# Norms of a decoder layer moved into the matmul loops that feed them, with one dependency key per token tile

## The chip, the cores and the metric

The kernel runs on the 8 NeuronCores of one Trainium2 chip. Every core runs the same program on its own share: half of one of the four prompts (1024 tokens, preceded by the 1024 tokens before them as history) and 4 of the 32 decode sequences (16 new tokens). No core waits for another. The metric is the device time of the slowest core, in microseconds (us).

## The reference

One decoder layer and a final norm, for prompt and decode tokens alike:

```
h   = rms_norm(x, g_mix);  z = h @ w_in
... convolution branch, dilated attention, two sigmoid gates ...
x   = x + (gate_conv * conv_out + gate_attn * attn_out) @ w_out
hf  = rms_norm(x, g_ffn)
x   = x + (silu(hf @ w_gate) * (hf @ w_up)) @ w_down
y   = rms_norm(x, g_final)
```

The model width is 2048, the hidden width of the feed-forward part 5632. `rms_norm` divides a token's 2048 values by the root of their mean square and multiplies by a gain. The outputs also hold the new convolution state and key and value buffers, which the change does not touch.

## The kernel before

Each core holds 1040 tokens at the end: eight tiles of 128 tokens and a ninth of 16. The program is written out by hand. A small scheduler (lines 85 to 146) appends each instruction to the list of its engine in the order of the source, and never moves one past another. It keeps, for each named key, the last writer and the readers, and puts a semaphore wait ahead of an instruction where a key demands it (`_wait`, line 85; `op`, line 106, whose emitting line 119 is the line of all compute instructions in the profile; `dma`, line 125, whose line 136 issues all transfers). TensorE does not wait for itself; the other engines do.

The stages that matter here, in order:

- **Gates and mix** (lines 949 to 981) computes the gated sum of both branches, transposed, into the tile `mixT` under one key of the same name. A barrier of all engines (line 998) follows.
- **Output projection** (lines 1014 to 1026): for each of 8 column blocks `jh` of `w_out` (256 columns) and each of 9 token tiles `t`, 16 matmuls into one of four PSUM banks, and one VectorE add into the residual `xacc` tile. Weights: four half buffers in W0 and W1. Blocks 4 and 5 use W0 and blocks 6 and 7 W1, so the last matmuls that read W1 are those of `jh = 7`.
- **Norm and transposes** (lines 1027 to 1033), after all 72 groups of the projection: `norm_tile` (line 343) is, on ScalarE, Square with a running sum, Ln and Exp of one value per token, and on VectorE one scalar_tensor_tensor (called STT below) over 2048 columns. The norm of tile t+1 is written ahead of the transposes of tile t, so two tiles are in flight. `transposes` (line 353) does two times 8 transposes on TensorE, into banks 4 and 5, copied out by ScalarE (first half) and VectorE (second half) into `hfT`, which is `mixT` again, under the one key.
- **Feed-forward** (lines 1041 to 1073): 11 hidden blocks of 512. W0 takes `w_gate`, W1 `w_up` and W2 `w_down`, each loaded by one transfer that GpSimd issues in that order once the last reader of its buffer is done. Per block, 4 hidden tiles by 3 token groups (347, 347 and 346 tokens): 16 gate matmuls, 16 up matmuls, a Silu on ScalarE and a multiply on VectorE. Then the down projection: 9 token tiles by 4 column blocks, 4 matmuls each, four PSUM banks in turn, and one VectorE add of 512 columns into `xacc`.
- **Final norm** (lines 1074 to 1084), after the whole down projection of the last block: per tile Square, Ln and Exp on ScalarE, STT on VectorE in place, and a 1 MB transfer to `y` that SyncE issues. All eight carry the key `y`, so each is issued only after the one before it has landed. The ninth, `ys` (16 tokens, 128 KB), has a key of its own.

Of the kernel before, what the change touches and what calls it, by code (L numbers as in the profile page):

```python
# [8 lines left out]
AF = mybir.ActivationFunctionType  # L9
ALU = mybir.AluOpType  # L10
AX = mybir.AxisListType

D = 2048
KC = 16
HID = 5632
NHS = 11
# [180 lines left out]
def build_program(stop_after=None, debug=()):  # L197
# [31 lines left out]
    y_d = dout("y", [1024, D])  # L229
    ys_d = dout("ys", [16, D])  # L230
# [8 lines left out]
    with contextlib.ExitStack() as st:  # L239
        S = Sched(nc, st)  # L240
# [3 lines left out]
        PSK = [('ps', i) for i in range(8)]  # L244
# [14 lines left out]
        def dbg(name, ap, key):  # L259
            if name not in debug:  # L260
                return
            shape = list(ap.shape)
            dt = ap.dtype
            o = dout("dbg_" + name, shape, dt)
            S.dma('sp', o, ap, reads=(list(key) if isinstance(key, (list, tuple)) and not isinstance(key[0], str) or isinstance(key, list) else [key]), writes=['dbg_' + name])
            dbg_outs[name] = o
# [13 lines left out]
        ssq = af(o, 1); o += 2  # L280
        rs = af(o, 1); o += 2
        rstd = af(o, 1); o += 2
        eps_norm = af(o, 1); o += 2
# [6 lines left out]
            W.append(ab(o, 4096)); o += 4096  # L290
        OB = o
        WK = ['W0', 'W1', 'W2']

        def vcol(row):
            return vecT[:, row:row + 1]
# [653 lines left out]
        for jh in range(8):  # L949
            if jh >= 1 and jh + 1 < 8:  # L950
                a4_load(jh + 1)
            hh = jh % 2
            wgc, wga, w2a, w2b = a4_views(hh)
            for n2 in range(2):
                n = 2 * jh + n2
                for (c0, nc_) in TGN:
                    pb_ = 4 * (it % 2)
                    q = it % 2
                    it += 1
                    wsl = slice(n2 * 128, (n2 + 1) * 128)  # L960
                    for k in range(KC):
                        S.op('pe', lambda e: e.matmul(PS[pb_][:, 0:nc_], lhsT=wgc[:, k, wsl], rhs=hT[:, k, c0:c0 + nc_], start=(k == 0), stop=(k == KC - 1)),
                             ['hT', 'W0h%d' % hh], [PSK[pb_]])
                    for k in range(KC):
                        S.op('pe', lambda e: e.matmul(PS[pb_ + 1][:, 0:nc_], lhsT=wga[:, k, wsl], rhs=hT[:, k, c0:c0 + nc_], start=(k == 0), stop=(k == KC - 1)),
                             ['hT', 'W1h%d' % hh], [PSK[pb_ + 1]])
                    for k in range(8):
                        S.op('pe', lambda e: e.matmul(PS[pb_ + 2][:, 0:nc_], lhsT=w2a[:, k, wsl], rhs=cT[:, k, c0:c0 + nc_], start=(k == 0), stop=(k == 7)),
                             ['cT', 'W2ah%d' % hh], [PSK[pb_ + 2]])
                    for k in range(4):  # L970
                        S.op('pe', lambda e: e.matmul(PS[pb_ + 3][:, 0:nc_], lhsT=w2b[:, k, wsl], rhs=oT[:, k, c0:c0 + nc_], start=(k == 0), stop=(k == 3)),
                             ['oT', 'W2bh%d' % hh], [PSK[pb_ + 3]])
                    S.op('act', lambda e: e.activation(out=sgc[q][:, 0:nc_], in_=PS[pb_][:, 0:nc_], func=AF.Sigmoid), [PSK[pb_]], ['sgc%d' % q])
                    S.op('act', lambda e: e.activation(out=sga[q][:, 0:nc_], in_=PS[pb_ + 1][:, 0:nc_], func=AF.Sigmoid), [PSK[pb_ + 1]], ['sga%d' % q])
                    S.op('dve', lambda e: e.scalar_tensor_tensor(out=t1[q][:, 0:nc_], in0=PS[pb_ + 2][:, 0:nc_], scalar=vcol(R_BPW + n), in1=sgc[q][:, 0:nc_], op0=ALU.add, op1=ALU.mult),
                         [PSK[pb_ + 2], 'sgc%d' % q, 'vecT'], ['t1%d' % q])
                    S.op('dve', lambda e: e.tensor_tensor(out=t2[q][:, 0:nc_], in0=PS[pb_ + 3][:, 0:nc_], in1=sga[q][:, 0:nc_], op=ALU.mult),
                         [PSK[pb_ + 3], 'sga%d' % q], ['t2%d' % q])
                    S.op('dve', lambda e: e.tensor_tensor(out=mixT[:, n, c0:c0 + nc_], in0=t1[q][:, 0:nc_], in1=t2[q][:, 0:nc_], op=ALU.add),
                         ['t1%d' % q, 't2%d' % q], ['mixT'])  # L980
        dbg('mixT', mixT[:, :, :], 'mixT')
        if stop_after == 'A4':
            S.barrier(('sp',))
            S.emit()
# [26 lines left out]
        TNP = [128] * 8 + [16]  # L1011
        load_gbc(1)
        it = 0
        for jh in range(8):
            if jh >= 4:
                a5_load(jh)
            ws, wkey = a5_buf(jh)
            for t in range(9):
                bk = it % 4
                it += 1  # L1020
                np_ = TNP[t]
                for k in range(KC):
                    S.op('pe', lambda e: e.matmul(PS[bk][0:np_, 0:256], lhsT=mixT[:, k, 128 * t:128 * t + np_], rhs=ws[:, k, :], start=(k == 0), stop=(k == KC - 1)),
                         ['mixT', wkey], [PSK[bk]])
                xs_ = xacc[0:np_, t, 256 * jh:256 * (jh + 1)]
                S.op('dve', lambda e: e.tensor_tensor(out=xs_, in0=PS[bk][0:np_, 0:256], in1=xs_, op=ALU.add), [PSK[bk], XK[t]], [XK[t]])
        hfT = mixT
        hb5 = [hblk5, hblk5b]
        norm_tile(xacc[:, 0, :], XK[0], hb5[0], 'hblk5_0')
        for t in range(9):  # L1030
            if t + 1 < 9:
                norm_tile(xacc[:, t + 1, :], XK[t + 1], hb5[(t + 1) % 2], 'hblk5_%d' % ((t + 1) % 2), np_=TNP[t + 1])
            transposes(hb5[t % 2], 'hblk5_%d' % (t % 2), lambda c0, t=t: hfT[:, c0:c0 + 8, 128 * t:128 * t + TNP[t]], 'mixT', banks=(4, 5), np_=TNP[t])
        dbg('x1', xacc[:, :, :], list(XK))
        dbg('hfT', hfT[:, :, :], 'mixT')
        if stop_after == 'A5':
            S.barrier(('sp',))
            S.emit()
            return nc, dbg_outs

        load_gbc(2)
        it = 0
        itd = 0
        for hs in range(NHS):
# [4 lines left out]
            for n4 in range(4):  # L1049
                wsl = slice(n4 * 128, (n4 + 1) * 128)  # L1050
                for (c0, nc_) in TGN:
                    q = it % 2
                    it += 1
                    pg, pu = q, 2 + q
                    for k in range(KC):
                        S.op('pe', lambda e, k=k, pg=pg, c0=c0, nc_=nc_, wsl=wsl: e.matmul(PS[pg][:, 0:nc_], lhsT=wg[:, k, wsl], rhs=hfT[:, k, c0:c0 + nc_], start=(k == 0), stop=(k == KC - 1)),
                             ['mixT', 'W0'], [PSK[pg]])
                    for k in range(KC):
                        S.op('pe', lambda e, k=k, pu=pu, c0=c0, nc_=nc_, wsl=wsl: e.matmul(PS[pu][:, 0:nc_], lhsT=wu[:, k, wsl], rhs=hfT[:, k, c0:c0 + nc_], start=(k == 0), stop=(k == KC - 1)),
                             ['mixT', 'W1'], [PSK[pu]])  # L1060
                    S.op('act', lambda e, q=q, pg=pg, nc_=nc_: e.activation(out=sgb[q][:, 0:nc_], in_=PS[pg][:, 0:nc_], func=AF.Silu), [PSK[pg]], ['sgb%d' % q])
                    S.op('dve', lambda e, q=q, pu=pu, n4=n4, c0=c0, nc_=nc_: e.tensor_tensor(out=aq[:, n4, c0:c0 + nc_], in0=PS[pu][:, 0:nc_], in1=sgb[q][:, 0:nc_], op=ALU.mult),
                         [PSK[pu], 'sgb%d' % q], ['aq'])
            for t in range(9):
                for j in range(4):
# [5 lines left out]
                             ['aq', 'W2', 'W2b'], [PSK[bk]])  # L1071
                    xs_ = xacc[0:np_, t, 512 * j:512 * (j + 1)]
                    S.op('dve', lambda e: e.tensor_tensor(out=xs_, in0=PS[bk][0:np_, :], in1=xs_, op=ALU.add), [PSK[bk], XK[t]], [XK[t]])
        for t in range(9):
            np_ = TNP[t]
            xt_ = xacc[0:np_, t, :]
            S.op('act', lambda e: e.activation(out=junk[0:np_, :], in_=xt_, func=AF.Square, accum_out=ssq[0:np_, :]), [XK[t]], ['junk', 'ssq'])
            S.op('act', lambda e: e.activation(out=rs[0:np_, :], in_=ssq[0:np_, :], func=AF.Ln, scale=1.0 / D, bias=eps_norm[0:np_, :]), ['ssq', 'epsc'], ['rs'])
            S.op('act', lambda e: e.activation(out=rstd[0:np_, :], in_=rs[0:np_, :], func=AF.Exp, scale=-0.5), ['rs'], ['rstd'])
            S.op('dve', lambda e: e.scalar_tensor_tensor(out=xt_, in0=xt_, scalar=rstd[0:np_, :], in1=gbc[0:np_, :], op0=ALU.mult, op1=ALU.mult), [XK[t], 'rstd', 'gbc'], [XK[t]])  # L1080
            if t < 8:
                S.dma('sp', y_d[128 * t:128 * (t + 1), :], xt_, reads=[XK[t]], writes=['y'])
            else:
                S.dma('sp', ys_d, xt_, reads=[XK[t]], writes=['ys'])
        S.barrier(('sp',))
        S.emit()
        return nc, dbg_outs
# [145 lines left out]
```

How the kernel before makes its waits and increments, by code:

```python
    def _wait(self, eng, tok, force=False):  # L85
        sem, val = tok
        if not force and eng == 'pe' and sem == 'p_pe':
            return
        if self.waited[eng].get(sem, 0) >= val:
            return
        self.waited[eng][sem] = val
        s = self.sems[sem]
        self.q[eng].append(lambda e, s=s, val=val: e.wait_ge(s, val))
        self.nwaits += 1
# [11 lines left out]
    def op(self, eng, fn, reads=(), writes=()):  # L106
        pk = [k for k in reads if isinstance(k, tuple) and k[0] == 'ps']
        if pk:
            reads = [k for k in reads if not (isinstance(k, tuple) and k[0] == 'ps')]
            writes = list(writes) + pk
        for t in self._deps(reads, writes):
            self._wait(eng, t)
        nm = 'p_' + eng
        self.cnt[nm] += 1
        s = self.sems[nm]
        rec = _Rec()
        fn(rec)
        meth, a, kw = rec.call
        self.q[eng].append(lambda e, meth=meth, a=a, kw=kw, s=s: getattr(e, meth)(*a, **kw).then_inc(s, 1))
        tok = (nm, self.cnt[nm])
        self._record(tok, reads, writes)
        self.ninst[eng] += 1
        return tok
# [1 line left out]
    def dma(self, queue, out, in_, reads=(), writes=(), **kw):  # L125
# [5 lines left out]
        for t in self._deps(reads, writes):  # L131
            self._wait(queue, t, force=True)
        self.cnt[nm] += 16
        s = self.sems[nm]
        self.q[queue].append(
            lambda e, s=s, out=out, in_=in_, kw=kw: e.dma_start(out=out, in_=in_, **kw).then_inc(s, 16))
        tok = (nm, self.cnt[nm])
        self._record(tok, reads, writes)
```

## Time and profile before

| what | us |
|---|---|
| median of 3 runs | 2891.15 (2885.85 to 3105.53) |
| the profiled execution, its own time | 2891.14 |
| its span on the slowest core | 2889.4 |
| spans of the eight cores | 2874.1 to 2889.4 |
| TensorE busy | 2343.6 (81%) |
| VectorE busy | 1008.0 (35%) |
| ScalarE busy | 574.1 (20%) |

The profile is of the slowest core. Times in its rows count from the start of the span. PE is TensorE, PEld its weight loads, DVE is VectorE, ACT is ScalarE, POOL is GpSimd, SP is SyncE; all buffers on the chip appear as `arena`, all PSUM banks as `ps`. In brackets stands how long the engine had been idle before an instruction, and what ended that.

### The profile page before, as it was taken

The numbers are of one execution on the slowest core, as the hardware profiler recorded it, in microseconds if no ns is written. First come the engines' busy times: TensorE is split into PE (matmuls) and PEld (weight loads), VectorE is DVE, ScalarE is ACT, GpSimd is POOL, SyncE is SP. The second block draws the span as 40 slices with busy tenths as digits, with TensorE's granted clock in tenths as the row PEclk, the third lists the DMA queues.
The fourth block names the chain that finished last, engine by engine and source line by source line (L and its number), as shares of the span: only waits on it lengthen the run. The fifth ranks groups of instructions, "written<-read, shape, count | busy, mean of one in ns | idle before, by whom it ended". The sixth has DMA issues, their size and how long they took to land.

```text
span 2889.4 us, 38637 instructions; the slowest of 8 cores (2874.1 to 2889.4 us)
## 1 busy us (share of the span) xinstructions
PE 2343.6 (81%) x14723; PEld 1379.2 (48%) x14723; DVE 1008.0 (35%) x1514; ACT 574.1 (20%) x1036; POOL 93.8 (3%) x94
## 2 busy tenths in 40 slices
PE   1692885788456369994999979799999999999994
PEld 0351442344123245452666658656555565555662
DVE  1341442455375332223222212422344323443226
ACT  1341442344322331104111100400000000000003
POOL 0000000000000000000011000000000000000000
PEclk9896997999755579997999999799999999999997
DMA  9549568766223622341366465532554424553332
GB/s 185 133 110 180 127 160 149 158 164 149 88 102 124 132 55 30 43 56 14 41 81 81 55 168 68 103 47 46 84 88 80 67 45 73 88 88 59 58 60 119
DMA packets 168986, 271.55 MB, mean 94 GB/s; under 512 B 5081, under 2 KB 146905, under 8 KB 157791
## 3 DMA queue, kind: packets, MB, share of 16 engines
q0 software_dynamic: 148384, 127.93, 30.7%
q1 hardware_dynamic: 20421, 141.15, 18.0%
q8 instruction: 121, 1.98, 0.3%
q14 instruction: 60, 0.49, 0.1%
HBM read 381.27 MB, written 59.99 MB: 153 GB/s over the span
## 4 chain that ended last, share of the span: by engine, by line
PE 77%; DMA 8%; DVE 6%; ACT 4%; another core or an unknown queue 3%; issue 2%; SPq 0%; DVEq 0%; ACTq 0%; POOLq 0%
PE ps L119 77%; DVE arena L119 6%; ACT arena L119 4%; DMA arena<-xext 3%; DMA arena<-w_in 1%; DMA arena<-xs 1%; DMA vso<-cv 1%; DMA convs<-arena 1%; DMA arena<-sel 0%; DMA arena<-state 0%; SPq L136 0%; DMA arena<-masks 0%; DMA vso<-arena 0%; DVEq L93 0%
## 5 line engine op out<-in xcount | busy, mean ns | idle before, releaser
L119 PE MATMUL ps<-arena 128*128 128x347 bf16 (+11 forms) x14723 | 2343.6, 320 | 508.6 <-DVE arena L119 254.0
L119 PEld LDWEIGHTS ps<-arena 128*128 128x128 bf16 (+3 forms) x14723 | 1379.2, 102 | 1472.5 <-issue 635.9
L119 DVE TENSOR_TENSOR arena<-ps,arena 128x512 f32<-128x512 f32 (+6 forms) x696 | 431.7, 625 | 767.8 <-PE ps L119 732.5
L119 ACT ACTIVATE arena<-ps 128x347 f32<-128x347 f32 (+3 forms) x279 | 131.3, 479 | 1142.2 <-PE ps L119 1142.2
L119 DVE TENSOR_TENSOR arena<-arena 128x128 f32<-128x128 f32 (+7 forms) x449 | 237.3, 548 | 276.8 <-ACT arena L119 250.0
L119 ACT COPY arena<-ps 128x512 f32<-128x512 f32 (+5 forms) x346 | 208.9, 641 | 542.2 <-PE ps L119 526.3
L119 ACT ACTIVATE arena<-arena 128x1 f32<-128x1 f32 (+9 forms) x275 | 205.3, 750 | 309.0 <-PE ps L119 158.3
L119 DVE SCALAR_TENSOR_TENSOR arena<-arena 128x2048 bf16<-128x2048 f32 (+2 forms) x68 | 159.9, 2351 | 152.4 <-ACT arena L119 152.4
L119 DVE SCALAR_TENSOR_TENSOR arena<-ps,arena 128x347 f32<-128x347 f32 (+3 forms) x75 | 43.4, 579 | 303.6 <-PE ps L119 269.9
L119 DVE CAST arena<-arena 128x512 bf16<-128x512 f32 (+2 forms) x111 | 48.1, 434 | 141.8 <-ACT arena L119 105.4
L136 POOL DMA_DIRECT2D arena<-w_in x33 | 37.9, 1152 | 1559.3 <-PE ps L119 1059.1
L119 DVE COPY arena<-ps 128x1024 bf16<-128x1024 bf16 (+1 forms) x67 | 44.8, 669 | 76.0 <-ACT arena L119 64.4
L119 ACT ACTIVATE arena<-ps,arena 128x357 f32<-128x357 f32 (+2 forms) x32 | 18.9, 591 | 217.2 <-PE ps L119 217.2
L119 DVE TENSOR_SCALAR arena<-ps,arena 128x512 f32<-128x512 f32 (+1 forms) x16 | 7.9, 493 | 128.6 <-ACT arena L119 127.1
L119 DVE TENSOR_REDUCE arena<-arena 128x16 f32<-128x2048 f32 x15 | 34.3, 2286 | 1.5
L136 POOL DMA_DIRECT2D arena<-w_gate x11 | 12.7, 1151 | 603.5 <-PE ps L119 603.5
L119 ACT ACT_TABLE_LOAD x8 | 10.3, 1283 | 44.0 <-PE ps L119 42.5
L136 POOL DMA_DIRECT2D arena<-w_down x11 | 8.3, 753 | 310.6 <-PE ps L119 310.6
L136 POOL DMA_DIRECT2D arena<-w_out x8 | 9.2, 1148 | 155.8 <-PE ps L119 155.8
L119 ACT ACTIVATION_READ_ACCUMULATOR arena<-arena 128x1 f32 (+1 forms) x68 | 14.0, 205 | 0.0
L136 POOL DMA_DIRECT2D arena<-w_up x11 | 12.6, 1142 | 41.2 <-PE ps L119 41.2
L119 ACT CAST arena<-ps 128x16 bf16<-128x16 f32 x4 | 0.9, 227 | 38.9 <-PE ps L119 38.9
(10 smaller groups left out, 25.9 us busy)
## 6 DMA issues: line engine op xcount, KB each, us to landing
arena<-xext SPq DMA_DIRECT2D x53, 1024.0 KB
arena<-w_in POOLq DMA_DIRECT2D x24, 1024.0 KB, 15.0
arena<-w_gate POOLq DMA_DIRECT2D x11, 2048.0 KB, 17.1
arena<-w_up POOLq DMA_DIRECT2D x11, 2048.0 KB, 25.3
arena<-w_down POOLq DMA_DIRECT2D x11, 2048.0 KB, 13.0
arena<-w_in POOLq DMA_DIRECT2D x9, 2048.0 KB, 42.3
arena<-ck SPq DMA_DIRECT2D x8, 1024.0 KB
arena<-cv SPq DMA_DIRECT2D x8, 1024.0 KB
```

Of the source, the lines that this page charges most:

```text
L119: self.q[eng].append(lambda e, meth=meth, a=a, kw=kw, s=s: getattr(e, meth)(*a, **kw).then_inc(s, 1))
L136: lambda e, s=s, out=out, in_=in_, kw=kw: e.dma_start(out=out, in_=in_, **kw).then_inc(s, 16))
```

## The change

It gives `mixT` nine keys, one per token tile; a matmul over a range of tokens names the keys of the tiles in its range. It moves the first norm into the last column block of the output projection: after the add of tile t come its norm and then the transposes of tile t-1. And it moves the final norm into the last down projection: after the four adds of tile t come its Square, Ln, Exp and STT and its transfer. No instruction is added or dropped, only the order of the lists and the waits differ.

```diff
+        def mxk(c0, ncols):
+            return ['mixT%d' % t for t in range(c0 // 128, min(8, (c0 + ncols - 1) // 128) + 1)]
+        MK_ALL = ['mixT%d' % t for t in range(9)]
...
-                         ['t1%d' % q, 't2%d' % q], ['mixT'])
+                         ['t1%d' % q, 't2%d' % q], mxk(c0, nc_))
...
+        def a5_norm(t):
+            norm_tile(xacc[:, t, :], XK[t], hb5[t % 2], 'hblk5_%d' % (t % 2), np_=TNP[t])
+
+        def a5_T(t):
+            transposes(hb5[t % 2], 'hblk5_%d' % (t % 2), lambda c0: hfT[:, c0:c0 + 8, 128 * t:128 * t + TNP[t]], 'mixT%d' % t, banks=(4, 5), np_=TNP[t])
...
-                         ['mixT', wkey], [PSK[bk]])
+                         ['mixT%d' % t, wkey], [PSK[bk]])
                 xs_ = xacc[0:np_, t, 256 * jh:256 * (jh + 1)]
                 S.op('dve', lambda e: e.tensor_tensor(out=xs_, in0=PS[bk][0:np_, 0:256], in1=xs_, op=ALU.add), [PSK[bk], XK[t]], [XK[t]])
-        norm_tile(xacc[:, 0, :], XK[0], hb5[0], 'hblk5_0')
-        for t in range(9):
-            if t + 1 < 9:
-                norm_tile(xacc[:, t + 1, :], XK[t + 1], hb5[(t + 1) % 2], 'hblk5_%d' % ((t + 1) % 2), np_=TNP[t + 1])
-            transposes(hb5[t % 2], 'hblk5_%d' % (t % 2), lambda c0, t=t: hfT[:, c0:c0 + 8, 128 * t:128 * t + TNP[t]], 'mixT', banks=(4, 5), np_=TNP[t])
+                if jh == 7:
+                    a5_norm(t)
+                    if t >= 1:
+                        a5_T(t - 1)
+        a5_T(8)
...
+        def final_norm(t):
...
-                             ['mixT', 'W0'], [PSK[pg]])
+                             mxk(c0, nc_) + ['W0'], [PSK[pg]])
...
-                             ['mixT', 'W1'], [PSK[pu]])
+                             mxk(c0, nc_) + ['W1'], [PSK[pu]])
...
-        for t in range(9):
...
+                if hs == NHS - 1:
+                    final_norm(t)
```

The body of `final_norm` is the body of the removed last loop, word for word.

## Rows read from the trace of the kernel before

**Rows 1.** The page, part 4: chain that ended last, shares of the span.

```profile
PE 77%; DMA 8%; DVE 6%; ACT 4%; another core or an unknown queue 3%; issue 2%; SPq 0%; DVEq 0%; ACTq 0%; POOLq 0%
```

**Rows 2.** Chain that ended last, in order of time: start, us, engine, output.

```profile
1728.00 109.70 PE ps L119 x976
...
1871.68 58.72 PE ps L119 x384
...
2820.94 31.35 PE ps L119 x144
...
2875.13 2.34 DVE arena L119
```

**Rows 3.** Timeline of the projection's last column block: start, us, engine, operation, shapes, count.

```profile
1823.73 0.42 DVE L119 TENSOR_TENSOR arena<-ps,arena 128x256 f32<-128x256 f32 x1 [1.09 <-PE ps L119]
1824.24 1.91 ACT L119 ACTIVATE arena<-arena 128x2048 bf16<-128x2048 f32 x1 [138.34 <-PE ps L119]
...
1827.62 2.39 ACT L119 ACTIVATE arena<-arena 128x1 f32<-128x1 f32 x3
...
1837.80 0.41 DVE L119 TENSOR_TENSOR arena<-ps,arena 16x256 f32<-16x256 f32 x1 [1.42 <-PE ps L119]
1838.14 2.33 DVE L119 SCALAR_TENSOR_TENSOR arena<-arena 128x2048 bf16<-128x2048 f32 x1
1838.34 1.14 POOL L136 DMA_DIRECT2D arena<-w_up  x1 [30.69 <-PE ps L119]
```

**Rows 4.** Timeline of the norm stage and the start of the feed-forward part.

```profile
1845.80 1.91 ACT L119 ACTIVATE arena<-arena 128x2048 bf16<-128x2048 f32 x1
...
1848.65 2.35 DVE L119 SCALAR_TENSOR_TENSOR arena<-arena 128x2048 bf16<-128x2048 f32 x1 [0.63 <-ACT arena L119]
...
1850.92 0.68 DVE L119 COPY arena<-ps 128x1024 bf16<-128x1024 bf16 x1
...
1867.61 2.34 DVE L119 SCALAR_TENSOR_TENSOR arena<-arena 16x2048 bf16<-16x2048 f32 x1 [1.08 <-ACT arena L119]
...
1870.20 0.85 PE L119 MATMUL ps<-arena 16*128 16x16 bf16 x16 [2.16 <-DVE arena L119]
...
1878.58 0.52 DVE L119 TENSOR_TENSOR arena<-ps,arena 128x347 bf16<-128x347 f32 x1 [7.15 <-PE ps L119]
...
1883.33 0.52 DVE L119 TENSOR_TENSOR arena<-ps,arena 128x347 bf16<-128x347 f32 x1 [4.22 <-PE ps L119]
```

**Rows 5.** Timeline of TensorE alone: first projection groups, then transposes of the norm stage.

```profile
1700.00 3.57 PE L119 MATMUL ps<-arena 128*128 128x256 bf16 x16 [4.25 <-DVE arena L119]
...
1708.17 1.91 PE L119 MATMUL ps<-arena 128*128 128x256 bf16 x16 [1.81 <-DVE arena L119]
...
1840.61 1.11 PE L119 MATMUL ps<-arena 128*128 128x128 bf16 x16 [2.92 <-DVE arena L119]
1843.47 1.87 PE L119 MATMUL ps<-arena 128*128 128x128 bf16 x16 [1.75 <-DVE arena L119]
```

**Rows 6.** The w_up transfer: its first issue to landing, then median of all eleven.

```profile
DMA to landing us min/median/max: 16.5/16.5/16.5
...
arena<-w_up POOLq DMA_DIRECT2D x11, 2048.0 KB, 25.3
```

**Rows 7.** Stretches of 2 us: length, busy of PE, PEld, DVE, ACT, POOL, clock, DMA.

```profile
1842.00:1844.00 2.00, 0.53 (x6) 0.56 (x7) 1.82 (x2) 2.00 (x2) 0.00 (x0) 0.50 1.17 164
...
1876.00:1878.00 2.00, 2.00 (x15) 1.32 (x14) 0.00 (x0) 1.74 (x2) 0.00 (x0) 1.00 0.00 0
```

**Rows 8.** Timeline of the last down projection: first tile's fourth add, and its Square.

```profile
2824.66 0.69 DVE L119 TENSOR_TENSOR arena<-ps,arena 128x512 f32<-128x512 f32 x1 [0.17 <-PE ps L119]
2825.45 1.91 ACT L119 ACTIVATE arena<-arena 128x2048 bf16<-128x2048 f32 x1 [7.18 <-DVE arena L119]
```

**Rows 9.** SyncE's issues at the end, and what it waited for (us, times, longest).

```profile
2884.14 0.33 SPq L136 DMA_DIRECT2D y<-arena  x1
...
SPq L93 <- DMA ys<-arena: 0.9, 1, 0.9
```

More of the change, by code:

```diff
@@ L979, in build_program @@
                     S.op('dve', lambda e: e.tensor_tensor(out=mixT[:, n, c0:c0 + nc_], in0=t1[q][:, 0:nc_], in1=t2[q][:, 0:nc_], op=ALU.add),
-                         ['t1%d' % q, 't2%d' % q], ['mixT'])
-        dbg('mixT', mixT[:, :, :], 'mixT')
+                         ['t1%d' % q, 't2%d' % q], mxk(c0, nc_))
+        dbg('mixT', mixT[:, :, :], list(MK_ALL))
         if stop_after == 'A4':
@@ L1013, in build_program @@
         it = 0
+        hfT = mixT
+        hb5 = [hblk5, hblk5b]
+        def a5_norm(t):
+            norm_tile(xacc[:, t, :], XK[t], hb5[t % 2], 'hblk5_%d' % (t % 2), np_=TNP[t])
+        def a5_T(t):
+            transposes(hb5[t % 2], 'hblk5_%d' % (t % 2), lambda c0: hfT[:, c0:c0 + 8, 128 * t:128 * t + TNP[t]], 'mixT%d' % t, banks=(4, 5), np_=TNP[t])
         for jh in range(8):
@@ L1023, in build_program @@
                     S.op('pe', lambda e: e.matmul(PS[bk][0:np_, 0:256], lhsT=mixT[:, k, 128 * t:128 * t + np_], rhs=ws[:, k, :], start=(k == 0), stop=(k == KC - 1)),
-                         ['mixT', wkey], [PSK[bk]])
+                         ['mixT%d' % t, wkey], [PSK[bk]])
                 xs_ = xacc[0:np_, t, 256 * jh:256 * (jh + 1)]
                 S.op('dve', lambda e: e.tensor_tensor(out=xs_, in0=PS[bk][0:np_, 0:256], in1=xs_, op=ALU.add), [PSK[bk], XK[t]], [XK[t]])
-        hfT = mixT
-        hb5 = [hblk5, hblk5b]
-        norm_tile(xacc[:, 0, :], XK[0], hb5[0], 'hblk5_0')
-        for t in range(9):
-            if t + 1 < 9:
-                norm_tile(xacc[:, t + 1, :], XK[t + 1], hb5[(t + 1) % 2], 'hblk5_%d' % ((t + 1) % 2), np_=TNP[t + 1])
-            transposes(hb5[t % 2], 'hblk5_%d' % (t % 2), lambda c0, t=t: hfT[:, c0:c0 + 8, 128 * t:128 * t + TNP[t]], 'mixT', banks=(4, 5), np_=TNP[t])
+                if jh == 7:
[3 more added lines that the diff above has]
+        a5_T(8)
         dbg('x1', xacc[:, :, :], list(XK))
-        dbg('hfT', hfT[:, :, :], 'mixT')
+        dbg('hfT', hfT[:, :, :], list(MK_ALL))
         if stop_after == 'A5':
@@ L1039, in build_program @@
             return nc, dbg_outs
+        def final_norm(t):
+            np_ = TNP[t]
+            xt_ = xacc[0:np_, t, :]
+            S.op('act', lambda e: e.activation(out=junk[0:np_, :], in_=xt_, func=AF.Square, accum_out=ssq[0:np_, :]), [XK[t]], ['junk', 'ssq'])
+            S.op('act', lambda e: e.activation(out=rs[0:np_, :], in_=ssq[0:np_, :], func=AF.Ln, scale=1.0 / D, bias=eps_norm[0:np_, :]), ['ssq', 'epsc'], ['rs'])
+            S.op('act', lambda e: e.activation(out=rstd[0:np_, :], in_=rs[0:np_, :], func=AF.Exp, scale=-0.5), ['rs'], ['rstd'])
+            S.op('dve', lambda e: e.scalar_tensor_tensor(out=xt_, in0=xt_, scalar=rstd[0:np_, :], in1=gbc[0:np_, :], op0=ALU.mult, op1=ALU.mult), [XK[t], 'rstd', 'gbc'], [XK[t]])
+            if t < 8:
+                S.dma('sp', y_d[128 * t:128 * (t + 1), :], xt_, reads=[XK[t]], writes=['y'])
+            else:
+                S.dma('sp', ys_d, xt_, reads=[XK[t]], writes=['ys'])
         load_gbc(2)
@@ L1073, in build_program @@
                     S.op('dve', lambda e: e.tensor_tensor(out=xs_, in0=PS[bk][0:np_, :], in1=xs_, op=ALU.add), [PSK[bk], XK[t]], [XK[t]])
-        for t in range(9):
[L1075 to L1084, printed above, removed]
+                if hs == NHS - 1:
+                    final_norm(t)
         S.barrier(('sp',))
```

## The prediction

> **What bounds the kernel now.** I read the chain of waits first: TensorE carries 77% of it [rows 1]. Followed in order of time, it leaves TensorE at two places that the change touches. Between the last projection matmuls and 1871.68, where the feed-forward matmuls begin, it runs through VectorE and ScalarE; and after 2852.3, where the last down projection ends, it runs through VectorE to 2877.5 [rows 2]. These are two norms of nine tiles with nothing beside them, some 34 and 37 us. If both vanished, the kernel would gain 2.5%. Then I read the timelines around both places for what one tile costs, alone and with a neighbour [rows 3, 4, 8], TensorE's own rows and its clock for what a gappy stretch does to it [rows 5, 7], and the transfers that start there [rows 6, 9].
>
> What decides is the order on VectorE. Its list is in program order, and the trace shows that it waits in that order: the first tile's Square starts at 1824.24, and ScalarE is through with that tile's Exp at about 1828.1 (the row of three that starts at 1827.62 is Ln, Exp and the next Square), but the STT starts only at 1838.14, when the last add written ahead of it ends [rows 3]. There the adds hold up the STT, which costs nothing. The change turns the two round: each STT stands ahead of the next tile's add, and waits for a Square that waits for the add before. So one tile's chain, add, Square, Ln, Exp, STT, must end before the next tile's begins. Before, two tiles were in flight.
>
> **The keys, and the gate stage.** No row changes there: the barrier behind it collects everything, so writing nine keys instead of one costs and gains nothing. In the feed-forward part the first group needs only tiles 0 to 2, but on TensorE its matmuls stand behind the transposes of tile 8, so the keys save just the copy of that tile, 1871.68 less 1871.05: 0.6 us, counted below.
>
> **The first norm, term by term.** The add of tile 0 ends at 1824.15 and Square starts 0.09 later. The STT can start at 1828.2 and ends at 1830.55 (2.35 us). The next tile's add (0.42) starts some 0.07 before that, as an independent instruction does [rows 3]; then 0.09 to Square, 2.85 from Square to STT and 2.35 of STT [rows 4]: 5.64 us, so STT 1 ends at 1836.2. From tile 2 on, VectorE's half of the copy of the tile before stands in the list too, 0.60 more (0.68 less its overlap) [rows 4]: a period of 6.24 us. Seven of them put the end of STT 8 at 1879.9. The small transposes of tile 8 take 1.1 us from there (1870.20 + 0.85 less 1869.95 [rows 4]), so the first gate matmul starts at 1881.0, against 1871.68: +9.3 us.
>
> TensorE hides in this period: transposes 1.87 and matmuls 3.57, both at the low clock [rows 5], are 5.44 of 6.24 us, and ScalarE's copy runs beside the STT.
>
> **The transfer behind it.** `w_up` waits for the last matmul that reads W1, that of tile 8. Before, it was issued at 1838.34, 33 us before the feed-forward part starts; the norms covered it. Now that matmul stands behind the transposes of tile 6. STT 6 ends at 1836.2 + 5 x 6.24 = 1867.4; transposes (1.9) and matmuls (3.57, low clock) end at 1872.9; the issue follows 0.65 later, as before [rows 3], at 1873.5. On GpSimd's queue only `w_down` stands behind it, not wanted for 50 us. Landing took 16.5 us with `w_down` in its wake [rows 6], the same situation, so 1890.0. The gate group is over at 1885.7 (16 matmuls at the low clock; a pair of groups takes 4.75 at the full one [rows 4]), so the up group waits 4.3 us: the cover is gone. At full clock the load lands at 1887.6 and is wanted at 1883.4: 4.2 us, much the same. The up group itself takes 2.4 us at the full clock and 4.75 at the low one; the clock, 0.50 among the gappy transposes and 1.00 at 1876 [rows 7], may stand either way after such a wait, so I take 3.5. The first multiply then starts at 1890.0 + 3.5 + 0.1 = 1893.6, against 1878.58 [rows 4]: **+15.0 us**, of which 9.3 are above. All at full clock gives 1890.1 (+11.5), all at low 1894.9 (+16.3).
>
> The rows disagree on which clock the interleaved matmuls get: the first projection groups, also with waits between them, went from 3.57 to 1.91 us within two groups, while the transposes stayed at 1.87, against 1.11 for the first [rows 5]. The Trainium skill ("TensorE: Matmul & The Clock Gate", section "HAM oscillation") speaks against loops cut up like this: waits between bursts of matmuls put the clock back to its lower level again and again. By it the term is 16.3, by the first row 11.5.
>
> **The final norm.** Tile 0's fourth add ends at 2825.35 and Square starts at 2825.45 [rows 8]. Here too ScalarE loads a function table ahead of the first Ln, as in the gap from 1826.15 to 1827.62, so I price Square to STT as for tile 0 of the first norm, 3.96 us [rows 3]. STT 0 runs from 2829.4 to 2831.75. Then per tile four adds of 0.69 [rows 8]. Each waits for the one before (same key): I price that at 0.09, the handover of rows 3, between 0 and 0.11 for bounds. So 3.03 - 0.07 + 0.09 + 2.85 + 2.35 = 8.25 us a tile, eight of them to 2897.75. TensorE hides here: it has four banks and refills them while VectorE is in the norm, 3.5 us of 8.25, or 7 at half the clock. The eight 1 MB writes now start some 8 us apart, and each is landed before the next is issued, so their queue no longer ends the kernel; only the 128 KB of `ys` are left. No row shows its landing alone: it ended 0.9 us after the wait for the last `y`, and the last 1 MB write and all behind it took 5.3 us to the end of the span [rows 9]. I take 3, about the middle: 128 KB beside 1 MB. End: 2897.75 + 0.1 + 3 = 2900.9, against 2889.4: **+11.5 us** (7.2 with free handovers and 1.0 of landing, 13.7 with 0.11 and 5.3).
>
> The ten other feed-forward blocks and all stages ahead of 1823 keep their order: 0. The sum is +26.5 us (18.7 to 30.0): a span of 2915.9, and, as the profiled execution's own time was 2891.14 and so equals the median shown, **2918 us**, 0.9% slower.
>
> **Rivals.** (a) *The norms do hide, and it is not slower.* Were adds free to pass a waiting STT, engines would set the pace: in the norm stage STT starts were 3.79 us apart (1848.65 to 1867.61, five tiles), so the feed-forward could start at 1862, 9.7 early. But `w_up`, issued at 1856.9, would land at 1873.4 and give back all but 1.6. The last stage would take 5.11 us a tile (four adds and an STT) and end 13.7 early. Together -15: 2876 us. It decides at the end where the period falls below (2889.4 - 3.1 - 2831.75)/8 = 6.8 us. Against it: the ten microseconds that a ready STT stood behind adds [rows 3], and the program order. Chance 0.07. The Trainium skill would expect this side: "Perfetto Trace Analysis", section "Optimization Strategy", says that interleaving stages with different limiting engines may help; by it the sum would be this -15.
> (b) *The load takes longer.* In later blocks `w_up` needed 25.3 us [rows 6], with `w_gate` ahead. Were it so here: 8.8 more, 2926 us. Against it: `w_gate` lands long before. Chance 0.08.
> (c) *TensorE becomes the bound at the low clock*, if its 5.44 us and a bank wait exceed the period: it would add under 1 us a tile, 2925 us. Chance 0.04.
>
> **How the numbers follow.** The forecast has 0.80, and 0.01 is left for the unforeseen. The range takes the bounds of the sum (2910 to 2921), 5 us on either side for the spread of the two nearest of the three runs (2885.85, 2891.15), and the nearer ends of (b) and (c): 2903 to 2929. About 2% is what a measurement of this kernel can tell from no change; that is 58 us. No case reaches it: faster 0.02, within 0.94, slower 0.04.
>
> **What would show it.** Right: in the last column block STT and 256-wide adds alternate on VectorE, some 6.2 us apart, with ScalarE as releaser; `w_up` is issued about 1873 and an up matmul waits for it; the last adds come in fours, 8.2 us apart; `ys` goes out as soon as it is ready. Wrong: adds of the next tile between a tile's add and its STT, a feed-forward start before 1872, or an end set by the `y` queue.

## The result and the profile after

The changed kernel is slower: 2921.83 us in the median of 8 runs (2920.37 to 3154.51), and the ratio of its runs to those of the kernel before is 1.0115, 95% interval [1.0100, 1.0129]. Half of the eight runs of the kernel before in this comparison, and one of these, fell in a slower state; the ratio leaves such runs out, and so the bare median of before (2963.22) can't be set against the one given here. Against the 2891 us on which the forecast stood, it said +26.5 us (0.9%) and the chip gave +33 (1.15%): inside the stated range of 2903 to 2929 us, and above the bounds of its own sum, 2910 to 2921. The profiled execution has a span of 2922.4 us, 33.0 more than before.

The chain of waits of the changed kernel, by engine, answers to [rows 1]; in order of time (start, us, engine, output), to [rows 2]:

```profile
PE 74%; DMA 10%; DVE 6%; ACT 5%; issue 3%; another core or an unknown queue 1%; SPq 0%; DVEq 0%; ACTq 0%; POOLq 0%
```

```profile
1861.84 2.01 ACT arena L119 x2
1864.63 2.36 DVE arena L119
1867.23 2.96 PE ps L119 x32
1870.83 21.98 DMA arena<-w_up
1892.94 57.39 PE ps L119 x368
...
2840.87 3.63 PE ps L119 x16
2845.38 2.01 ACT arena L119 x2
...
2917.13 2.34 DVE arena L119
```

A transfer has come into the chain that was not in it before: `w_up`, for 22 us. After it TensorE leads for ten blocks, as before, and the last stage goes from tile to tile through ScalarE and VectorE, one behind the other. Now the last column block of the projection, changed kernel, to set against [rows 3, 4]:

```profile
1849.40 1.91 ACT L119 ACTIVATE arena<-arena 128x2048 bf16<-128x2048 f32 x1 [2.63 <-PE ps L119]
...
1852.19 2.35 DVE L119 SCALAR_TENSOR_TENSOR arena<-arena 128x2048 bf16<-128x2048 f32 x1 [2.94 <-ACT arena L119]
...
1854.45 0.69 DVE L119 COPY arena<-ps 128x1024 bf16<-128x1024 bf16 x1
...
1855.06 0.42 DVE L119 TENSOR_TENSOR arena<-ps,arena 128x256 f32<-128x256 f32 x1
1855.62 1.91 ACT L119 ACTIVATE arena<-arena 128x2048 bf16<-128x2048 f32 x1 [2.63 <-PE ps L119]
...
1858.41 2.35 DVE L119 SCALAR_TENSOR_TENSOR arena<-arena 128x2048 bf16<-128x2048 f32 x1 [2.93 <-ACT arena L119]
```

The order STT, copy, add, Square, STT is there, with VectorE idle 2.9 us a tile for ScalarE, and ScalarE idle 2.6 us. (The rows put that second wait down to TensorE; the add that Square needs ended 0.14 us before it, at 1855.48, so it is the add that Square waits for.) STT starts are 6.22 us apart (forecast 6.24). Then the transfers, and the first feed-forward groups:

```profile
1870.83 1.14 POOL L136 DMA_DIRECT2D arena<-w_up  x1 [63.60 <-PE ps L119]
...
1879.46 0.33 SPq L136 DMA_DIRECT2D arena<-gb  x1
...
1892.94 27.29 PE L119 MATMUL ps<-arena 128*128 128x347 bf16 x164 [7.71 <-DMA arena<-w_up]
1897.85 0.52 DVE L119 TENSOR_TENSOR arena<-ps,arena 128x347 bf16<-128x347 f32 x1 [16.98 <-PE ps L119]
...
1903.25 0.52 DVE L119 TENSOR_TENSOR arena<-ps,arena 128x347 bf16<-128x347 f32 x1 [4.88 <-PE ps L119]
```

The up matmuls wait 7.7 us. Counted from the add of tile 0 (1823.31 here, 1823.73 before), the first multiply comes after 74.5 us instead of 54.9: +19.7. The next group gives 0.65 more (5.40 us behind it instead of 4.75). Two of these rows matter most: the issues of `w_up` and of `gb`, the 1 MB of final gains. In stretches of 2 us (columns as in [rows 7]):

```profile
1878.00:1880.00 2.00, 0.36 (x8) 0.29 (x8) 1.99 (x2) 0.00 (x0) 0.00 (x0) 0.50 1.04 147
...
1884.00:1886.00 2.00, 1.24 (x5) 0.32 (x3) 0.00 (x0) 0.68 (x1) 0.00 (x0) 0.68 0.99 258
1886.00:1888.00 2.00, 0.00 (x0) 0.00 (x0) 0.00 (x0) 1.06 (x2) 0.00 (x0) 1.00 1.00 267
...
1890.00:1892.00 2.00, 0.00 (x0) 0.00 (x0) 0.00 (x0) 0.00 (x0) 0.00 (x0) 0.50 1.12 164
...
1894.00:1896.00 2.00, 2.00 (x8) 1.06 (x7) 0.00 (x0) 0.00 (x0) 0.00 (x0) 0.50 0.94 168
```

While the gains cross the load, the core's traffic goes from 147 to 267 GB/s (in the run below that loads the gains later it stays at 156 to 161 in this stretch), and TensorE's clock, just back at its upper level (1.00, 2.4 GHz) after the gate group, falls to the lower (0.50, 1.2 GHz) in the wait: the up group of 16 matmuls takes 4.9 us. The last stage, changed kernel, answers to [rows 8]:

```profile
2852.63 0.69 DVE L119 TENSOR_TENSOR arena<-ps,arena 128x512 f32<-128x512 f32 x1 [0.17 <-DVE arena L119]
...
2854.36 0.69 DVE L119 TENSOR_TENSOR arena<-ps,arena 128x512 f32<-128x512 f32 x1 [0.17 <-DVE arena L119]
2855.15 1.91 ACT L119 ACTIVATE arena<-arena 128x2048 bf16<-128x2048 f32 x1 [5.81 <-DVE arena L119]
...
2857.93 2.35 DVE L119 SCALAR_TENSOR_TENSOR arena<-arena 128x2048 f32<-128x2048 f32 x1 [2.88 <-ACT arena L119]
2860.20 0.69 DVE L119 TENSOR_TENSOR arena<-ps,arena 128x512 f32<-128x512 f32 x1
...
2919.55 0.33 SPq L136 DMA_DIRECT2D ys<-arena  x1
```

Four adds, each 0.17 us behind the one it depends on, then 2.88 us of waiting, then the STT: 8.43 us a tile, once 8.71. From the start of the last down projection to the end of the span it takes 81.5 us, against 68.5 [rows 2]: +13.1, as the unrounded values give it. `ys` goes out as soon as it is ready, 2.9 us before the end of the span. Sum: -0.4 (start) + 19.7 + 0.65 + 13.1 = 33.0.

### The profile page after: what moved, and what is told of

Same layout as the page of the kernel before. It is cut to its first block, busy times and chain, and to the rows that moved or that the text cites. A ratio compares the mean times of both kernels' runs of the same rounds, so it can differ in the third digit from the quotient of the medians.

```text
span 2922.4 us, 38620 instructions; the slowest of 8 cores (2899.4 to 2922.4 us)
## 1 busy us (share of the span) xinstructions
PE 2363.8 (81%) x14723; PEld 1380.4 (47%) x14723; DVE 1006.3 (34%) x1514; ACT 574.7 (20%) x1036; POOL 93.8 (3%) x94
## 4 chain that ended last, share of the span: by engine, by line
PE 74%; DMA 10%; DVE 6%; ACT 5%; issue 3%; another core or an unknown queue 1%; SPq 0%; DVEq 0%; ACTq 0%; POOLq 0%
PE ps L119 74%; DVE arena L119 6%; ACT arena L119 5%; DMA arena<-w_in 3%; DMA arena<-xext 3%; DMA arena<-xs 1%; DMA convs<-arena 1%; DMA arena<-w_up 1%; DMA vso<-cv 1%; DMA arena<-sel 0%; SPq L136 0%; DMA arena<-state 0%; DVEq L93 0%; ACT L119 0%
## 5 line engine op out<-in xcount | busy, mean ns | idle before, releaser
L119 ACT ACTIVATION_READ_ACCUMULATOR arena<-arena 128x1 f32 (+1 forms) x68 | 13.9, 205 | 0.0
## 6 DMA issues: line engine op xcount, KB each, us to landing
arena<-w_down POOLq DMA_DIRECT2D x11, 2048.0 KB, 13.5
```

The lines of the kernel that those rows point to most:

```text
L119: self.q[eng].append(lambda e, meth=meth, a=a, kw=kw, s=s: getattr(e, meth)(*a, **kw).then_inc(s, 1))
```

## The experiments

**Theory:** VectorE's program order puts the chain of one tile behind that of another, twice; and the load of `w_up`, now uncovered, is stretched by a transfer that used to come after it. **Rivals:** that interleaving itself sets the pace (engine rates, low clock, handovers); that the load is slow for a cause of its own.

**The keys alone** (both norms back in their old places):

> Only the keys are split; both norms stay where they were. Expected: the feed-forward part starts at most 0.6 us earlier, because its first matmuls no longer wait for the copy of tile 8, and nothing else moves: ratio 0.998 to 1.002. A rival in which nine keys bring waits of their own would show a later start.

Measured: 2886.11, 2887.12 and 2889.98 us, against 2891.22 and 2891.85 for the kernel before on the same chip; too few for an interval. The keys cost nothing, and at most a little comes of them: the first multiply comes 54.5 us behind the first add, 0.4 earlier than before.

**The first norm alone:**

```diff
-                if hs == NHS - 1:
-                    final_norm(t)
+        for t in range(9):
+            final_norm(t)
```

> Only the first norm is moved (and the keys are split); the final norm stays behind the whole down projection. If the two moves cost separately, as the traces suggest, this one keeps the later start of the feed-forward part (first multiply some 19 to 20 us later than before) and the end of the kernel before (about 68 us from the start of the last down projection to the end of the span): +20 us, about 2909 us, ratio 1.007. If instead the two share a cause (a lower clock, say), the tail would be longer too, and the time nearer to that of the full change, ratio 1.0115.

Measured: 2909.9 and 2911.2 us; two values only, no interval. Before, on the same chip: eleven runs of 2888 to 2894 us, against which this is some +20, and two of 2912 and 2918, which widen the intervals of the three other runs on that chip (the final norm alone, the gains later, each STT one tile later). First multiply 73.7 us behind the first add, last stage 68.8 us. **The final norm alone** (the first norm written behind the projection again):

> Only the final norm is moved (and the keys are split); the first norm keeps its two tiles in flight. Expected: the feed-forward part starts as before, less at most 0.6 us for the keys, the last stage takes 81 to 82 us from the start of the last down projection instead of 68: +13 us, about 2902 us, ratio 1.0045. The rival that the splitting of the keys itself costs something would show a later feed-forward start here.

Measured: ratio 1.0041 [1.0014, 1.0068]; first multiply 54.3 us behind the first add, last stage 81.6 us. The two moves cost separately, some 20 and 13 us, and add up.

**The gains later:**

```diff
-        load_gbc(2)
...
+            if hs == 0:
+                S.dma('sp', gbc, gb_d[2:3, :].partition_broadcast(128), reads=['aq'], writes=['gbc'])
```

> The full change, with one thing moved: the 1 MB transfer of the final gains, which SyncE issued as soon as the last STT of the first norm was done, in the middle of the w_up transfer, waits until the first block's gate and up groups are done. If it was this transfer that stretched w_up from 16.5 to 22 us, w_up lands in 15 to 18 us, the wait of the up matmuls falls from 7.7 to 2 to 4 us, and the kernel gains 4 to 6 us against the full change (ratio to before 1.009 to 1.010). The rival, that w_up is slow because all cores now load at about the same time or because of the descriptors on GpSimd, leaves landing at 20 to 22 us and the time at ratio 1.0115.

Measured: ratio 1.0079 [1.0041, 1.0118]; the interval holds both answers, and so the times do not show a gain; the trace has to decide. Chain of waits of this run:

```profile
1867.31 4.51 PE ps L119 x32
1872.46 18.70 DMA arena<-w_up
1891.30 56.09 PE ps L119 x368
```

On the slowest core `w_up` lands in 18.7 us, not 22; over the eight cores the mean falls from 19.7 to 16.5 (table below). So the gains took some 3 us of it. The wait, forecast at 2 to 4 us, is still 6.4, and the first multiply comes 72.2 us behind the first add, only 2.4 earlier than in the changed kernel. This core's landing is 2 us longer than the 16.5 of [rows 6], and four cores have 18 or more (17.9 to 18.8); and the burst of matmuls and transposes ahead of the issue took 4.51 us here, 2.96 there, so that `w_up` was also issued 1.5 us later, counted from the first add.

**The first w_down earlier**, on top of that:

```diff
             if jh >= 4:
                 a5_load(jh)
+            if jh == 7:
+                S.dma('pool', W[2][:, 0:8192].rearrange("p (k n) -> p k n", k=4), w_down[0:512, :].rearrange("(k p) n -> p k n", p=128), writes=['W2', 'W2b'])
...
-            S.dma('pool', wd, w_down[512 * hs:512 * (hs + 1), :].rearrange("(k p) n -> p k n", p=128), writes=['W2', 'W2b'])
+            if hs > 0:
+                S.dma('pool', wd, w_down[512 * hs:512 * (hs + 1), :].rearrange("(k p) n -> p k n", p=128), writes=['W2', 'W2b'])
```

> The full change with the final gains loaded late (as in the run before), and in addition the first w_down transfer is issued behind the last w_out transfer, some 60 us earlier, so that nothing follows w_up on GpSimd's queue. With the gains late, w_up landed in 13.7 to 15.1 us on the four cores that issued it first and in 17.9 to 18.8 us on the four that came 7 to 14 us later, one of each kind in every pair of neighbouring cores. If the later core pays for its partner's w_down transfer, landing falls to 13.5 to 15 us on all eight, the wait for w_up on the slowest core shrinks by another 3 to 4 us, and the time is about 2914 us (ratio 1.007 against the kernel before). The rival, that late cores are slow for another reason (GpSimd's descriptors, VectorE's copies at the same time), leaves 18 us on them.

Measured: 2914.76 to 2918.58 us in four runs, median 2916.24 (before on that chip: 2891.22 and 2891.85), 2 us above the forecast. Chain of waits of its slowest core:

```profile
1864.20 5.39 PE ps L119 x32
1870.24 16.02 DMA arena<-w_up
1886.39 56.39 PE ps L119 x368
```

The first multiply comes 70.7 us behind the first add: 15.8 later than before, where the prediction had 15.0. Landing (16.0) and the burst ahead of the issue (5.39) are here what it had counted on (16.5 and 5.47). The burst, 2.4 us longer than in the changed kernel, hides a part of what the quicker landing gives.

Landing of the first `w_up`, us from issue, from the trace of each core:

| core | before | after | gains late | and w_down early |
|---|---|---|---|---|
| 0 | 14.1 | 22.2 | 18.7 | 14.5 |
| 1 | 16.9 | 20.2 | 13.7 | 14.1 |
| 2 | 17.4 | 17.2 | 18.1 | 14.0 |
| 3 | 14.1 | 21.4 | 15.1 | 16.0 |
| 4 | 13.7 | 16.6 | 18.8 | 16.0 |
| 5 | 17.9 | 20.1 | 14.9 | 14.2 |
| 6 | 14.1 | 22.0 | 14.6 | 13.9 |
| 7 | 16.5 | 18.0 | 17.9 | 14.3 |
| mean | 15.6 | 19.7 | 16.5 | 14.6 |

In the first and third columns each pair of neighbours (0 and 1, 2 and 3, and so on) has one core at 13.7 to 15.1 and one at 16.5 to 18.8, and the slower one is always the one that issued later, as it also is in the second column. (Each core counts from its own start, so this is no common clock; by these counts the later core of the third column is 4 to 7 us behind, not 7 to 14 as the expectation has it.) With no `w_down` on the way, six are at 14.5 or below and two at 16.0. A core's own `w_down` alone can't be the cause, since the faster cores have it behind them too; the partner's fits. That the pair shares something was not tried on its own, and the two at 16.0 are not explained.

**W1 free early:** the weights of column blocks 6 and 7 go to W2.

```diff
-            wi, hh = (jh % 4) // 2, jh % 2
+            wi, hh = (0, 1, 0, 2)[jh // 2], jh % 2
...
-            return ws_, 'W%dh%d' % (wi, hh)
+            return ws_, ('W2ah%d' % hh if wi == 2 else 'W%dh%d' % (wi, hh))
...
```

The line left out makes the first `w_down` wait for both halves of W2.

> The full change, except that the weights of column blocks 6 and 7 of the output projection go to W2, so that W1 is free after block 3 and w_up can be issued right behind w_gate, at about 1807, long before its use. Program order on VectorE is untouched. If the cost of the first move is the serial chain (some 9 us) plus an uncovered load (some 10 us, with the clock that the wait costs), the up group follows the gate group without a wait and the first multiply of the feed-forward part starts at about 1887 instead of 1897.9; the time is about 2911 us, ratio 1.0075. If the wait for w_up only stands where another would come (the low clock, the copies of the last tile), the first multiply stays at 1893 or later and the ratio at 1.01.

Measured: ratio 1.009 [1.007, 1.011]; median of four 2914.86 us; span of the profiled run 2912.0. The interval holds both 1.0075 and 1.01, so here too the trace decides. Its rows, the chain and then VectorE:

```profile
1880.92 59.06 PE ps L119 x392
```

```profile
1888.15 0.52 DVE L119 TENSOR_TENSOR arena<-ps,arena 128x347 bf16<-128x347 f32 x1 [6.50 <-PE ps L119]
```

No wait for `w_up` is left. The first add is at 1824.10, so the first multiply comes 64.05 us behind it, 9.2 more than before: this is the serial chain alone, forecast at 9.3. The other 10.5 us of the changed kernel belong to the uncovered load; by the spans of the two profiled runs it is 10.4 (2922.4 less 2912.0), by the two ratios some 7, and each of these is known only to some 5 us.

**Each STT one tile later**, in both norms:

```diff
...
-                    a5_norm(t)
-                    if t >= 1:
-                        a5_T(t - 1)
-        a5_T(8)
+                    nrm_act(t)
+                    if t >= 1:
+                        a5_stt(t - 1)
+                    if t >= 2:
+                        a5_T(t - 2)
+        a5_stt(8)
+        a5_T(7)
+        a5_T(8)
...
-                    final_norm(t)
+                    nrm_act(t)
+                    if t >= 1:
+                        final_stt(t - 1)
+        final_stt(8)
```

The definitions are left out: `nrm_act` is Square, Ln and Exp of a tile, `a5_stt` and `final_stt` its STT, the latter with its transfer out.

> The full change, but each STT stands one tile later on VectorE: behind the add of tile t+1 in the first norm (transposes one tile later too), behind the four adds of tile t+1 in the final norm; the reciprocal root of each tile has a column of its own, and Square writes to the scratch tile. Work and counts are the same. If the cost of the change is VectorE waiting in program order for the chain of the same tile, the periods fall from 6.2 to about 3.8 us and from 8.4 to about 5.8 us, the feed-forward start comes some 15 to 18 us earlier than in the full change, with w_up still landing late, and the last stage ends before that of the kernel before: 2870 to 2885 us, ratio 0.992 to 0.998. If the engines' own rate, the low TensorE clock or PSUM sets the period, the periods stay at 6.2 and 8.4 us and the ratio at 1.0115.

Measured: ratio 0.9967 [0.9931, 1.0004], where the changed kernel has 1.0115; the interval reaches 1, so it is not shown to be faster than the kernel before. Its profiled span, 2887.7 us, is 34.7 below that one's. VectorE in the first and the last stage of this run:

```profile
1855.14 0.41 DVE L119 TENSOR_TENSOR arena<-ps,arena 128x256 f32<-128x256 f32 x1
1855.47 2.34 DVE L119 SCALAR_TENSOR_TENSOR arena<-arena 128x2048 bf16<-128x2048 f32 x1
...
1860.34 2.34 DVE L119 SCALAR_TENSOR_TENSOR arena<-arena 128x2048 bf16<-128x2048 f32 x1
```

```profile
2846.80 2.34 DVE L119 SCALAR_TENSOR_TENSOR arena<-arena 128x2048 f32<-128x2048 f32 x1
...
2852.25 2.34 DVE L119 SCALAR_TENSOR_TENSOR arena<-arena 128x2048 f32<-128x2048 f32 x1
```

The STT no longer waits; the periods fall from 6.22 to 4.87 and from 8.43 to 5.45 us, with the same instructions (the reciprocal root's own column and Square's other target come with the new order, and were not tried alone). Program order was the cause, and the rival of engine rates falls. The first period is above the forecast 3.8: the transposes and their copies now hold one another up (VectorE is idle 1.59 us a tile ahead of its copy, TensorE 1.66 us for ScalarE's), and `w_up` still lands late (21.5 us, a wait of 7.5). So the first multiply is still 6.4 us later behind the first add than before, and the last stage 13.5 us shorter (55.0).

**A version made from these:** all matmuls of the last column block first, four STTs among the later adds, gains late, `w_down` early, a key per column block for the last adds, STTs one tile later at the end.

```diff
...
+                    if t <= 5:
+                        nrm_act(t)
+                    for u in {3: [0], 5: [1], 7: [2], 8: [3]}.get(t, []):
+                        a5_stt(u)
+        for t in range(9):
+            a5_T(t)
+            if t + 4 < 9:
+                a5_stt(t + 4)
+            if t + 6 < 9:
+                nrm_act(t + 6)
...
```

> A version made from what the runs showed; the work is that of the reference. First norm: all matmuls of the last column block stand first on TensorE, so w_up is issued at about 1838 again; four tiles are normalised while they run, STTs standing behind later adds (two more scratch tiles), the rest between the transposes. Final norm: each STT one tile late, and the four adds of a tile no longer wait for each other (a key per column block). The final gains are loaded behind the first block's gate and up groups, the first w_down transfer earlier. If program order on VectorE and the exposed w_up are the whole cost, the feed-forward part starts 8 to 12 us earlier than in the kernel before and the last stage takes 54 to 56 us instead of 68: 2865 to 2872 us, ratio 0.991 to 0.9935. If interleaving itself costs (low clock, contention), it stays at 0.997 or above, where the lagged version was.

Measured: 2860.46 and 2861.99 us, below the 2865 to 2872 expected. Once more, for an interval:

> The version made from the runs once more, with more rounds, for an interval: 2860 to 2863 us, ratio 0.989 to 0.991, as its two single values (2860.46, 2861.99) and the 2888 to 2891 us of the kernel before say; a value above 0.995 would mean that those were chance.

Measured: ratio **0.9908** [0.9891, 0.9926]; 2858.69 to 2866.67 us in four runs. The chain of the second run, and VectorE in its last stage:

```profile
1859.16 59.63 PE ps L119 x392
```

```profile
2827.28 2.35 DVE L119 SCALAR_TENSOR_TENSOR arena<-arena 128x2048 f32<-128x2048 f32 x1
2829.54 2.49 DVE L119 TENSOR_TENSOR arena<-ps,arena 128x512 f32<-128x512 f32 x4
2831.93 2.35 DVE L119 SCALAR_TENSOR_TENSOR arena<-arena 128x2048 f32<-128x2048 f32 x1
```

The period at the end is 4.65 us, and the last stage takes 49 us (2809.5 to 2858.8), better than the 54 to 56 expected. The first multiply comes 47.2 us behind the first add, 7.6 earlier than before; 8 to 12 were expected.

## Why the prediction was right and where it was wrong

- **The period of the first norm, and the chain alone: right.** 6.22 against 6.24 us; +9.2 without the load against 9.3.
- **The transfer behind it: the step that failed, in size.** The wait for `w_up` was foreseen, but its term was priced at 5.7 us and cost 10.5. The issue came 2.3 us sooner than forecast, counted from the first add: the burst behind STT 6 took 2.96 us, where 5.47 had been counted at the low clock. That was luck of the clock, since the same burst took 2.95 or 2.96 us on four cores of this run and 4.42 to 5.39 on the others. Landing took 22.0 us instead of 16.5. The up group took 4.9 instead of the 3.5 taken, as the clock was low (the forecast's upper case). The landing is where the step failed. The prediction took [rows 6] for "the same situation", with only `w_down` on the way. It was not: SyncE's load of the gains waits for the last STT, and so it was moved as well, from behind the load (issued 1870.02, when `w_up` and `w_down` had landed) into its midst. The prediction looked at GpSimd's queue and not at SyncE's. Of the 5.5 us that landing took longer, moving the gains away gave some 3 back, and the rest went when the first `w_down` was moved too; why that one cost so much is argued above and not shown. With both moved the whole term is 15.8 us, against 15.0 predicted. The prediction's rival (b), a longer landing, named the effect with another cause, and argued it away by `w_gate` alone. The Trainium skill ("DMA: Bandwidth & Descriptors", section "Issuing engines are not separate DMA queues") says that transfers issued by different engines run on the same 16 DMA engines and interleave; the landings of 19.7 us with and 16.5 without the gains, in the mean of eight cores, agree.
- **The clock.** By the rule of the Trainium skill that the prediction names ("TensorE: Matmul & The Clock Gate", section "HAM oscillation"), the term was to be 16.3, by the nearest row 11.5; it was 19.7, for the landing. This trace agrees with that rule in the long wait (0.50 at 1894) and in some of the interleaved bursts only: 16 matmuls and 16 transposes took 2.85 us on some tiles and 5.28 on another. Rival (c), TensorE as the bound, did not come: STT starts are 6.22 us apart on tiles of either kind.
- **The final norm: right in mechanism, 1.6 us short.** +13.1 against 11.5. An add that depends on the one before follows 0.17 us behind it, not 0.09 and outside the bound of 0.11; a tile takes 8.43 us, not 8.25: eight tiles by 0.18 are 1.4, and one of them was 0.3 longer. [rows 8] already has 0.17 between these adds, but puts it down to TensorE. The landing of `ys` (3 us) was right, and the `y` queue no longer ends the kernel, as said.
- **The keys: right**, nothing to be seen in the times; with both norms in their old places, and with the final norm alone moved, the first multiply comes 0.4 and 0.5 us earlier, forecast 0.6. **Rival (a)** was rightly put low for this order; in another order it comes true. With the Trainium skill's advice that interleaving may help ("Perfetto Trace Analysis", section "Optimization Strategy") the version at 0.9908 agrees, and the change at 1.0115 does not.
- **Sums and bounds.** The final norm's upper bound is 0.4 us short: 11.45, 0.5 for three handovers a tile at 0.11 instead of 0.09, and 2.2 for the landing make 14.1, not 13.7. The sum's bounds with 5 us on either side make 2905 to 2926, and no figure named leads from there to 2903 and 2929. The 2% that a measurement was said to tell from no change was too coarse: the interval of this comparison is 0.3% wide.

## What to carry to other kernels

On an in-order engine, before moving a chain into a loop, look at what stands behind the chain's last instruction in the engine's list. The last instruction waits for the whole chain and holds up all behind it, so let it stand one or two tiles later and give its operand a place of its own. Then ask what the loop's last instruction released, here a weight buffer, and what the moved instructions released, here a gain buffer: both transfers move too, and they can meet.

## What was not expected of the hardware

A dependent VectorE add into the same tile starts 0.17 us behind the end of the one before it (one column block each, in a row), and with a key of its own for each block four adds took 2.49 us together (the row of x4 above) instead of 3.27 (2851.78 to 2855.05 in the changed kernel). And the same load of `w_up` took some 14 or 18 us, as it seems, but was not tried on its own, according to what the neighbour core was loading.
